# A decoder trunk on eight cores: scores in another bank, a slab load behind the roots, a sample head's work later, two pairs of buffers exchanged, and some loads later

### What does this kernel compute?

```python
# layer 1, per head and chunk of 128 tokens
scores = jnp.einsum('bihd,bjhd->bhij', q, k) * decay[None]
o = jnp.einsum('bhij,bjhe->bihe', scores, v)
o = o + jnp.einsum('bihd,bhde->bihe', q, s0) * cross[None, :, :, None]
s1 = jnp.exp(L * lg)[None, :, None, None] * s0 + jnp.einsum('bjhd,bjhe->bhde', k_dec, v)
...
y = (jax.nn.silu(g.astype(jnp.float32)) * o).astype(x.dtype) @ w_out
# layer 2
u, v, g = jnp.split(x @ w_in, 3, axis=-1)
u = jax.nn.gelu(u, approximate=False)
v = _layer_norm(jax.nn.gelu(v, approximate=False), ln_g, ln_b)
...
mixed = jnp.einsum('gij,bcjgd->bcigd', ws, vc) + jnp.transpose(b_s[:, :chunk])[None, None, :, :, None]
y = u * mixed.reshape(B, L, MLP_WIDTH).astype(x.dtype) * jax.nn.silu(g)
# both
xp = _layer_norm(ALPHA * xp + fp, ln_gain[i], ln_bias[i])
```

### Which lines change?

- The scores of all chunks but those of the last unit go to bank Z, where the small transposes are, in place of X.
- R0 and R1 exchange their memory with R2 and R3. They are loaded in unit 15, ahead of the gains; R2 and R3 at the start of unit 16, once unit 14's chunks are done. In layer 2 gvs and the sample's gains move with them.
- The last head's sample: its transposes at tile 9 (before 7), its output projection and residual at tile 10 (8), the transposes of its row at tile 13 (11), the load of xs at 9 (7).
- Slab 16 is loaded at tile 6 (before: in unit 16) and slab 17 at tile 8 (before: ahead of tile 4).
- The loads for the spatial weights' set-up are at tile 6 (before 4).
- In both halves of layer 2 the load of the slab s0 + 8 stands behind the eight roots of v (before: ahead of them).
- The last two transposes of x1 come at v tiles 3 and 5 (before 1 and 3).

```diff
--- before.py
+++ after.py
@@ -127,7 +127,7 @@
         cosb = [at(f"cosb{i}", p0 + 8192 + 4096 * i, [128, TB], F32) for i in range(2)]
         sinb = [at(f"sinb{i}", p0 + 10240 + 4096 * i, [128, TB], F32) for i in range(2)]
         ropet = [at(f"ropet{i}", p0 + 16384 + 2048 * i, [128, TB], F32) for i in range(6)]
-        R = [at(f"R{i}", p0 + 4096 * i, [128, D], F32) for i in range(4)]
+        R = [at(f"R{i}", p0 + 4096 * ((i + 2) % 4), [128, D], F32) for i in range(4)]
         lnb = at("lnb", p0 + 16384, [128, 2, D], F32)
         xb = [at(f"xb{i}", p0 + 24576 + 2048 * i, [128, D], BF16) for i in range(2)]
 
@@ -174,9 +174,9 @@
         gelu = [at(f"gelu{i}", a0 + 75776 + 2048 * i, [128, 512], F32) for i in range(3)]
         tanh = [at(f"tanh{i}", a0 + 81920 + 2048 * i, [128, 512], F32) for i in range(2)]
         mixt = [at(f"mixt{i}", a0 + 86016 + 2048 * i, [128, 512], F32) for i in range(2)]
-        lgb = at("lgb", p0, [NS, D], F32)
-        lbb = at("lbb", p0 + 4096, [NS, D], F32)
-        gvs = at("gvs", p0 + 8192, [NS, 2048], F32)
+        lgb = at("lgb", p0 + 8192, [NS, D], F32)
+        lbb = at("lbb", p0 + 12288, [NS, D], F32)
+        gvs = at("gvs", p0, [NS, 2048], F32)
         ysb = at("ysb", p0 + 24576, [NS, 2048], BF16)
 
         ssg = [at(f"ssg{i}", a0 + 90112 + 2048 * i, [NS, 512], F32) for i in range(2)]
@@ -449,7 +449,7 @@
             def scores(g):
                 m, c = divmod(g, 4)
                 par, cs = m % 2, slice(c * 128, (c + 1) * 128)
-                pt, free = take(('sc', g), X)
+                pt, free = take(('sc', g), X if g >= NG - NCH else Z)
                 if c == 0:
                     need((id_ld, 16))
                     need((rope_pool, 4 * m + 4))
@@ -607,12 +607,12 @@
             for tc in range(4, 16):
                 if tc == 4:
                     read_out(NG - 2)
-                if tc == 7:
+                if tc == 9:
                     sample_T(('g', 3), gts, 4, (sgt_pool, 4))
-                if tc == 8:
+                if tc == 10:
                     need((strn_dve, strn_no[('g', 3)] + 1))
                     sample_out(0, gTs, 12, RING + (PO,))
-                if tc == 11:
+                if tc == 13:
                     sample_T(('x', 0), xsb, 8, (sxb_act, 1))
                 if tc == 10:
                     need((ones_pool, 1))
@@ -632,8 +632,8 @@
                     need(slab_need(sl))
                     for j in range(8):
                         tc = 8 * hf + j
-                        if hf == 0 and s == 0 and j in (1, 3):
-                            flush(14 + j // 2)
+                        if hf == 0 and s == 0 and j in (3, 5):
+                            flush(14 + j // 4)
                         pt, free = take(('v', hf, s, j), next_bank('v', (0, 1, 2, 3)))
                         if s == 0:
                             need((fl_act, tc + 1))
@@ -820,15 +820,15 @@
                     sample_sum(3)
                 if tc == 6:
                     sample_normal(3)
-                if tc == 10:
+                if tc == 12:
                     act.activation(xsb[:], Rs[:], AF.Copy)._wait_ge(sln_dve, 1).then_inc(sxb_act, 1)
                 x1_T(tc - 2)
             x1_bf16(15)
             for hf in range(2):
                 for s in range(4):
                     for j in range(8):
-                        if hf == 0 and s == 0 and j in (1, 3):
-                            x1_T(14 + j // 2)
+                        if hf == 0 and s == 0 and j in (3, 5):
+                            x1_T(14 + j // 4)
                         i = 32 * hf + 8 * s + j
                         if 8 * s + j >= 3:
                             act.wait_ge(gv_dve, i - 2)
@@ -885,7 +885,7 @@
                     dve.wait_ge(cst_ld, 48)
                 if g >= 2:
                     dve.wait_ge(po_full, g - 1)
-                dve.tensor_tensor(scb[g % 2][:], bank[X][:, 0:128], mask[:, g // 16, :], ALU.mult)._wait_ge(sc_full, g + 1).then_inc(sc_dve, 1)
+                dve.tensor_tensor(scb[g % 2][:], bank[home[('sc', g)]][:, 0:128], mask[:, g // 16, :], ALU.mult)._wait_ge(sc_full, g + 1).then_inc(sc_dve, 1)
 
             def state(g):
                 dve.wait_ge(pu_full, g + 1)
@@ -1258,7 +1258,7 @@
                         load_slab(2 * n + c // 2)
                     if n % 4 == 3 and c == (2 if n == NU - 1 else 3):
                         load_slab(3 * (n // 4 + 2))
-                    if c == 1 and n % 4 == 0 and n > 0:
+                    if c == 1 and n % 4 == 0 and 0 < n < NU:
                         load_slab(3 * (n // 4 + 1) + 1)
                     if c == 1 and n % 4 == 1 and n > 1:
                         load_slab(3 * (n // 4 + 1) + 2)
@@ -1281,22 +1281,24 @@
                         rstd(smvt, NS, (smv_dve, n // 4), srstd_pool, True)
             rstd(lmvt[3], 128, (lmv_dve, 4), lrstd_pool, False)
             gated(NG - 1)
-            load_slab(17)
             for tc in range(4, 16):
                 if tc == 5:
                     sample_sum(3)
                 if tc == 6:
                     rstd(smvt, NS, (smv_dve, 4), srstd_pool, True)
                     sample_gated(3)
-                if tc == 8:
+                if tc == 10:
                     rstd(smvt, NS, (smv_dve, 5), srstd_pool, False)
                 rstd(lmvt[tc % 4], 128, (lmv_dve, tc + 1), lrstd_pool, False)
+                if tc in (6, 8):
+                    load_slab(13 + tc // 2)
             for hf in range(2):
                 s0 = 16 + 16 * hf
-                for i in range(2, 9):
+                for i in range(2, 8):
                     load_slab(s0 + i)
                 for j in range(8):
                     rstd(vmvt[j], 128, (vmv_dve, 8 * hf + j + 1), vrstd_pool, False)
+                load_slab(s0 + 8)
                 load_slab(s0 + 9)
                 if hf == 1:
                     rstd(smvt, NS, (smv_dve, 6), srstd_pool, False)
@@ -1411,13 +1413,13 @@
                     g = 4 * (n - 1) + c
                     if n == NU - 1 and c == 3:
                         sp.wait_ge(rope_pool, 4 * NU)
+                        load_R(0)
+                        load_R(1)
                         load_ln(0)
+                    if n == NU and c == 0:
+                        sp.wait_ge(po_full, 4 * (NU - 1))
                         load_R(2)
                         load_R(3)
-                    if n == NU and c == 0:
-                        sp.wait_ge(po_full, 4 * (NU - 1))
-                        load_R(0)
-                        load_R(1)
                     load_state(g + 3)
                     if g > 1:
                         store_gated(g - 2)
@@ -1442,6 +1444,7 @@
                 if tc == 4:
                     store_gated(NG - 2)
                     store_gated(NG - 1)
+                if tc == 6:
                     sp.wait_ge(po_full, NG)
                     sp.dma_start(out=wsTf[:], in_=v3(di['wsT'], 8)).then_inc(set_ld, 16)
                     sp.dma_start(out=bsb[:], in_=v3(di['bsp'][0, :].partition_broadcast(128), 8)).then_inc(set_ld, 16)
```

### What does the profiler show before the change?

The page is one execution under the profiler, slowest core; times in us unless marked ns, Lnnn a source line. Parts: engine busy times, 40 slices in busy tenths (PEclk is TensorE's granted clock), DMA queues, the critical chain, the costliest instruction groups (busy, mean ns, idle before and its releaser), DMA issues.

```text
span 1202.4 us, 16516 instructions; the slowest of 8 cores (1188.7 to 1202.4 us)
## 1 busy us (share of the span) xinstructions
PE 1080.9 (90%) x5501; PEld 491.3 (41%) x5610; DVE 754.6 (63%) x1150; ACT 446.2 (37%) x651; POOL 529.2 (44%) x707
## 2 busy tenths in 40 slices
PE   4599998999899989859868989999999997999996
PEld 1244443444344434324323444444444443444442
DVE  1166666666666666837558756655567638655587
ACT  0255565655556556424212243333300322433200
POOL 4066666665666566625222212433332106543332
PEclk9889999999999999999989999999999998999998
DMA  9969897579766886998877779444453843343322
GB/s 155 200 181 232 209 252 195 180 192 236 205 195 184 214 205 201 174 242 166 189 192 164 187 145 182 94 71 71 71 124 139 153 79 71 76 75 62 79 103 110
DMA packets 103061, 187.97 MB, mean 156 GB/s; under 512 B 40112, under 2 KB 48592, under 8 KB 96560
## 3 DMA queue, kind: packets, MB, share of 16 engines
q1 hardware_dynamic: 77072, 98.69, 30.0%
q0 software_dynamic: 8496, 54.66, 28.5%
q10 hardware_dynamic: 17408, 33.56, 7.7%
HBM read 172.14 MB, written 61.01 MB: 194 GB/s over the span
## 4 chain that ended last, share of the span: by engine, by line
PE 71%; DVE 10%; DMA 8%; issue 5%; POOL 4%; SPq 1%; ACT 1%; DVEq 0%; ACTq 0%; POOLq 0%
PE ps L685 17%; PE ps L551 10%; PE ps L641 9%; PE ps L434 9%; PE ps L432 7%; PE ps L445 7%; DMA sb_stu<-st 3%; DMA sb_R<-x 2%; PE ps L484 2%; DMA sb_slab<-w 2%; DVE sb_ropet L913 2%; PE ps L473 2%; DVE sb_R L988 1%; DVE sb_lstt L989 1%; POOL sb_lmvt L1171 1%
## 5 line engine op out<-in xcount | busy, mean ns | idle before, releaser
L685 PE MATMUL ps<-sb_XT,sb_slab 128*128 128x512 bf16 x998 | 231.1, 381 | 14.4 <-ACT sb_gvs L844 9.3
L685 PEld LDWEIGHTS ps<-sb_XT,sb_slab 128*128 128x128 bf16 x1024 | 98.1, 98 | 122.6 <-ACT sb_gvs L844 9.8
L1327 POOL TENSOR_TENSOR sb_YT<-sb_gelu,sb_mixt 128x512 bf16<-128x512 f32 x64 | 81.2, 1270 | 139.4 <-DVE sb_mixt L1132 131.9
L432 PE MATMUL ps<-sb_XT,sb_slab 128*128 128x512 bf16 x498 | 123.3, 389 | 16.1 <-DMA sb_slab<-w 12.0
L434 PE MATMUL ps<-sb_slab,sb_XT 128*128 128x512 bf16 x498 | 125.1, 393 | 4.4 <-DMA sb_slab<-w 3.3
L926 DVE SCALAR_TENSOR_TENSOR sb_stu<-sb_stu,ps 128x1024 f32<-128x1024 f32 x64 | 78.0, 1219 | 75.3 <-PE ps L516 56.1
L445 PE MATMUL ps<-sb_slab,sb_XT 128*128 128x512 bf16 x495 | 122.0, 387 | 0.8
L551 PE MATMUL ps<-sb_slab,sb_gTi 128*128 128x512 bf16 x498 | 116.3, 387 | 5.1 <-DMA sb_gTi<-gscr 2.9
L741 ACT ACTIVATE sb_s1b<-sb_stu 128x1024 bf16<-128x1024 f32 x64 | 67.6, 1057 | 134.1 <-DVE sb_stu L926 132.8
L551 PE MATMUL ps<-sb_slab,sb_YT 128*128 128x512 bf16 x502 | 110.7, 379 | 4.7 <-DVE sb_tanh L1143 2.4
L641 PE MATMUL ps<-sb_slab,sb_XT 128*128 128x512 bf16 x500 | 112.1, 382 | 1.7 <-DVE sb_R L988 1.1
(11 more groups left out here) (153 smaller groups left out, 1735.3 us busy)
## 6 DMA issues: line engine op xcount, KB each, us to landing
sb_slab<-w POOLq DMA_DIRECT2D x47, 1024.0 KB, 13.3
sb_stu<-st SPq DMA_DIRECT2D x64, 512.0 KB, 6.5
ss<-sb_stu ACTq DMA_DIRECT2D x64, 512.0 KB, 5.5
gscr<-sb_gt SPq DMA_DIRECT2D x64, 128.0 KB, 6.4
sb_R<-x SPq DMA_DIRECT2D x16, 512.0 KB, 5.4
x1scr<-sb_R SPq DMA_DIRECT2D x16, 512.0 KB, 4.1
sb_R<-x1scr SPq DMA_DIRECT2D x16, 512.0 KB, 4.1
y<-sb_R SPq DMA_DIRECT2D x16, 512.0 KB, 2.7
```

What stands on the lines that cost most here:

```text
L432: ins = pe.matmul(pt, col[s % 6][:, i, k, :], XT[:, b, k, :], start=(k == 0), stop=(k == 7))
L685: ins = pe.matmul(pt, col[sl % 6][:, t, k, :], XT[:, 2 * hf + bl, k, :], start=(k == 0), stop=(k == 7))
L1327: pool.tensor_tensor(YT[:, 4 * u[1] + u[2], 512 * u[3]:512 * u[3] + 512], gelu[q % 3][:], mixt[q % 2][:], ALU.mult).then_inc(yt_pool, 1)
```

### How fast was the old version?

| what | value |
|---|---|
| median of 3 runs | 1207.88 us (1203.39 to 1210.01) |
| the profiled execution's own time | 1203.98 us |
| its span (slowest core; the cores 1188.7 to 1202.4) | 1202.4 us |
| TensorE busy | 1080.9 us (90%) |
| VectorE busy | 754.6 us (63%) |
| ScalarE busy | 446.2 us (37%) |
| GpSimd busy | 529.2 us (44%) |
| TensorE busy in 480 to 540, 600 to 660, 960 to 1020 us | 44.30, 42.69, 49.48 of 60 us each |
| granted clock in the same stretches | 0.96, 0.91, 0.91 |
| DMA busy share in the same stretches | 0.95, 0.70, 0.45 |

### What did the forecast say?

TensorE is busy 1080.9 of 1202.4 us, so only its waits can be won back. 10 + 9 + 2 + 7 + 2 = 30 us, about 2 of clock, from 1207.9; 3 given back: 1179 us, range 1168 to 1195.

### Did it help?

The edit saved 2.8% of the run time.

The changed kernel took 1174.87 us (median of 4 runs) against 1205.64 us for the kernel before on the same chip; the ratio of the two is 0.9723, with a 95% interval of 0.9661 to 0.9784. It is faster. In every kernel here some executions take 1.5% longer or more, most of them with a lower granted clock on the cores of one die; the times given as medians of several runs include them, the ratios leave them out.

What follows compares the result with a forecast made beforehand.

Steps and rivals of the forecast that it cites:

- The homes of the x tiles: Gate of layer 1's output projection: with homes exchanged R0 is asked for roughly 10 us or more earlier; 10 of 13.2 us.
- The scores' bank: Scores: the update no longer waits for masked scores (11.8 us), but VectorE still masks before adding the state; 2 us.
- The slab behind the roots: Second half of layer 2: GpSimd computes roots before waiting with the slab, shortening TensorE's 9.3 us wait for ScalarE; 7 us.
- The sample work two tiles later, with the later loads: Sample's transposes: the gated sample (11.5 us wait) is there two tiles later, the x tile should land sooner; 9 us.
- The waits for XT, x1's transposes: TensorE's waits for XT, 4.6 us before the change: 2 us of them won.
- The granted clock: Clock, which falls to 0.91 in the stretches with the waits: about 2 us won.
- 3 us given back for the transposed loads of the gated tiles: Transposed loads of the gated tiles: a faster TensorE meets them sooner, so 3 us of the gain are given back.
- The forecast's way to the other side: State loads delayed by earlier R0 and R1, outer products wait, transposed loads late: 1215 us; slower given 0.02.

### Why was the prediction right in sum and wrong in its terms?

The main cause of the measured outcome is that three waits of TensorE were taken away, in three stages that do not overlap: the update's wait for the masked scores, the first residual's wait for an x tile that was asked for late, and the wait behind GpSimd, which was held by a slab's load. Put into the kernel before alone, these three took it to 1172.6 us, with a ratio of 0.9674 (0.9578 to 0.977); the whole change stands at 1174.9 us and 0.9723 (0.9661 to 0.9784). The rest of the change gave the median core 6.5 us more and the slowest core nothing. Forecast were 1179 us and a gain of about 29; it was 31. Six of the seven terms of that sum were off, and their errors cancelled: that the sum came out so near is luck.

- **The homes of the x tiles: 10 us forecast, 9.7 measured.** With the old homes put back alone the output stage took 169.0 us in the median core instead of 159.3. The reason was right in the main: x tile 0 could not be asked for while head 3's q, k and v lay in its memory. In that run this held the request until 504.9 us; it left SyncE's queue only at 512.3, since it stood there behind a load that waits for a state's store, and with the homes exchanged it left at 496.1. So some 9 of the 16 us are the memory's and 7 the queue's. Whether an earlier request alone would do as well was not tried.
- **The scores' bank: 2 us forecast, 13 measured.** This is the step that failed most. It said that VectorE masks before it adds the state, so that the next user of banks X and Y waits all the same. With the scores back in bank X alone, layer 1 took 520.4 us instead of 507.2. Two things were missed. The update now lies done in X and Y while VectorE is still busy with rotary work, so the state addition follows the mask at once, without 0.77 us for the update. And at the starts of three heads the wait of 2.6 us was followed by matmuls at a lower clock: eight took 3.17 us instead of 1.90, and the mean granted clock of 20 us around it was 0.91 instead of 1.00. The forecast had looked for the clock only in the long stretches of waits. Of the 13 us about 7 are the same matmuls taking longer (TensorE busy for 440.2 us of that stage from 60 us on, with the change 433.3) and about 6 idle time (19.6 against 14.0 us).
- **The slab behind the roots: 7 us forecast, 12 to 14 measured.** The mechanism was right and the term too small. With the load ahead of the roots again, the stretch from the last v to the last u or gate matmul took 143.4 us instead of 129.1; in the kernel before it took 140.8. With the change 1.4 us of TensorE's wait of 9.3 was left; the rest of the difference is clock (0.74 over the 20 us around the wait, 1.00 with the change), and waits of 1.2 and 3.9 us for late VectorE and ScalarE work, where 2.0 stood with the change.
- **The sample work two tiles later, with the later loads: 9 us forecast, 1 and 3 measured in the median core.** With the sample work alone put back early, the output stage took 160.1 us instead of 159.3, and the whole 1167.6 us, not slower. The 11.5 us had been read as the price of the gated sample; they were the x tile's lateness, seen where TensorE happened to stop. When the sample's transposes moved away, TensorE stopped at x1's instead, for 11 to 24 us. With the slabs and set-up loads early again the stage took 162.3 us. The forecast had the x tile land sooner without these loads beside it. Tile 5 did, after 3.9 to 5.5 us instead of 7.0 to 9.3 in the kernel before, but the loads now met tile 7, which took 7.5 to 15.1 us instead of 4.6 to 6.3.
- **The waits for XT, x1's transposes: 2 us less forecast; they rose from 4.6 to 11 to 24 us.** The later transposes of the last two x1 tiles did act: the stretch from the first v to the first u matmul fell from 58.9 to 56.4 us in every kernel that had them but one (57.1, with the sample work early), and was 58.9 where the three parts stood alone.
- **The granted clock: 2 us forecast.** With the same matmuls TensorE was busy for 1070.9 us instead of 1080.9 in the slowest core, so about 10 us of the gain are a higher clock. They lie inside the figures above, 7 of them in the stage of the scores.
- **3 us given back for the transposed loads of the gated tiles.** They were not lost: TensorE waits less for these loads than before (0 to 2.6 us on the eight cores, before 1.9 to 4.3). They cost in another place, SyncE's queue. The chain of waits of the changed kernel in the output stage, slowest core, has it three times:

```profile
550.21 5.86 SPq L1372
556.22 6.49 DMA sb_R<-x
...
577.65 4.47 SPq L1372
582.23 0.52 SPq L1449
582.80 0.42 SPq L1450
583.32 0.38 SPq L1452
583.85 15.12 DMA sb_R<-x
...
606.42 4.05 SPq L1372
610.63 11.45 DMA sb_R<-x
```

L1372 is the transposed load, and L1449 to L1452 are the set-up loads. The transposed load holds the queue for 4 to 6 us, then the request for an x tile goes out, lands 6 to 15 us later, and VectorE, and through it TensorE, waits. The same pieces stand in the chain of the kernel before (9.66 us for the transposed load, 9.15 for the x tile) and in that of the kernel with the sample work early (3.45 and 17.31), so moving the sample work only moved the name of the wait. It also bears on why the slowest core gained 7 us less than the median one: its x tile 7 took 15.12 us where the fastest core's took 10.25 at the same step. That tile is asked for within 2 us of the set-up loads and a slab's load; in the two changed kernels with these loads early it took 4.1 to 5.5 us, and the slowest core's output stage 165.6 and 167.0 us instead of 171.1. Why it varies from core to core beside them was not isolated.

The forecast's way to the other side, that x tiles asked for earlier delay the loads of the states, did not occur: VectorE waited for no state's load between 470 and 620 us, and TensorE's wait for VectorE's addition of the states at the scores fell from 13.2 us to 0.2, with 3.1 at the transposes beside them.

### What carries over to other kernels?

A buffer that two chains share makes each wait for the other's readers. Ask of each wait not only who released it but what would have been done meanwhile: an operation that can be finished before its consumer is free is worth more than its own wait. Look at the granted clock around short waits too; a repeated idle of 2.6 us had a price beyond itself, here about 7 of 13 us.

Before moving work away from the instruction at which an engine stops, find what is late. If it is a loop through a queue, the stop turns up at the next instruction that needs the same loop: the stage was 159.3 us long with the work moved and 160.1 without. Loads that are moved out of the way of one tile can meet the next; look at what will be asked for beside them.

In a queue that mixes loads with other work, put a request that waits for a far event behind the short work that others need now: one line moved on GpSimd was worth 12 to 14 us here.

### What was not expected of the hardware?

- One wait of 2.6 us in a stage in which TensorE is busy for 439 of 460 us goes with a mean granted clock of 0.91 over 20 us; with waits of 1.0, 0.6 and 0.3 us in its place the clock was 1.00, at all three heads.
- Issuing one transposed load occupied SyncE's queue for 2.3 to 14.9 us (median 3.5, 16 of them), while an ordinary load of an x tile occupied it for 0.33 to 1.37 us (median 0.47, 16 of them).
- The second half of the normalisation on VectorE (L996), an operation with two inputs in SBUF, took 2.20 us in unit 16 and 1.28 in the later tiles, on the same shapes. In unit 16 a GpSimd product of two tiles in SBUF (L1220) runs beside it:

```profile
521.39 1.26 POOL L1220 TENSOR_TENSOR sb_gt<-sb_on,sb_sg 128x512 bf16<-128x512 f32 x1
521.53 2.20 DVE L996 SCALAR_TENSOR_TENSOR sb_R<-sb_R,sb_lmvt,sb_lnb 128x1024 f32<-128x1024 f32 x1 [0.53 <-POOL sb_lmvt L1173]
...
604.22 1.28 DVE L996 SCALAR_TENSOR_TENSOR sb_R<-sb_R,sb_lmvt,sb_lnb 128x1024 f32<-128x1024 f32 x1 [0.85 <-POOL sb_lmvt L1173]
```

  In the changed kernel all 31 with such a product beside them on the eight cores took 2.20 us, and the other 225, of both layers, 1.28 to 1.58. It goes the other way too: GpSimd's first step of the root (L1171) took 1.31 us while the first half of the normalisation ran on VectorE (L994, 1.28 us), and 0.21 where it began together with it; there the second step (L1173) took 1.38 instead of 0.57. No run took the overlap away.
